# First modulation summed in four wide groups, first squares summed on TensorE, GpSimd's elementwise work moved to VectorE, in a hybrid decoder layer on eight cores

## The chip, the cores and the metric

The kernel runs on the 8 cores of one Trainium2 chip, on two dies of four cores. Each core computes one block of 128 tokens, with no exchange between cores: whatever a core needs of the earlier blocks it computes again. The time is device microseconds of the slowest core, the median of several executions. The engines are named as the profile names them: PE (TensorE), PEld (its weight loads), DVE (VectorE), ACT (ScalarE), POOL (GpSimd) and SP (the queue that issues nearly all loads).

## The reference

One decoder layer on 1024 tokens of width 1024, in float32:

```
ada = silu(c) @ w_ada + b_ada                       # w_ada 1024 x 6144: shift1, scale1, gate1, shift2, scale2, gate2
h = rms_norm(x, norm1_g) * (1 + scale1) + shift1
aq, ak, av, rq, rk, rv, rg = split(h @ w_in)        # w_in 1024 x 2816
attn = sliding_window_sink_attention(aq, ak, av)    # 8 heads of 64, two K/V heads, window 128, QK-norm
ret  = multiscale_retention(rq, rk, rv, rg)         # 4 heads of 128, chunks of 128, a running state
x = x + gate1 * (concat(attn, ret) @ w_out)
h = rms_norm(x, norm2_g) * (1 + scale2) + shift2
x = x + gate2 * (square(relu(h @ w_mlp1)) @ w_mlp2) # 1024 -> 4096 -> 1024
```

## The kernel before

Every large product is done in three passes on TensorE: a float32 operand is split into a rounded part `hi` (ACT copies it) and a remainder `lo = f - hi`, and `passes` adds hi*hi, hi*lo and lo*hi. So each piece of weight costs a copy on ACT and a subtraction on DVE or POOL before PE can use it. All engines run straight-line code in a fixed order, tied by semaphores; an instruction that waits holds everything behind it on its engine.

**First stage.** The retention state needs keys and values of all eight blocks. Blocks 0, 1 and 2 (`FIRST` = 3, 384 columns together) are projected at once, k-tile by k-tile (`KT` = 8 tiles of 128 rows of `w_in`). Ahead of that stand: the squares of x (ACT, L940), their sum over the tiles (DVE reductions into `ssf`, L1231, and two matmuls with ones, L567), the root (ACT) and its reciprocal (DVE, L1237); and the first modulation, shift1 and scale1. These are vector-by-matrix products: for tile k, `mod1_steps(k)` runs over eight row blocks of `w_ada` with a 256-column multiply-add each (L1148, L1151), in two accumulators in turn, `mod1_sum` adds the two (L1156), two one-column matmuls turn the sums into a column (`mod1_columns`, L578), and `mod1_column` (L1161 to L1164) makes shift1 and a1. Then ACT modulates x (`first_modulated`, L884 and L886), POOL makes `ht_lo` (L444) and `wkv_lo` (L441), and PE does the eighteen matmuls of the tile (`block_step`, L489, L491, L493). In PE's order, `mod1_columns(k + 2)` stands inside tile k, behind its first block. DVE scales tiles 0 to 3 of x, POOL tiles 4 to 7 (L448).

**Middle.** The projections of the own block (kv, q, rq, rg) alternate with the projections of blocks 3 to 7, into which attention and retention are hooked. Meanwhile DVE sums the second modulation and the gates: `mod2_row` (L1212) and `gate_row` (L1224), one multiply-add of 2048 columns for each 1 MB unit loaded. The units of `STREAM` (mod1, kv, `MIXED`, then w_out and the MLP) pass through four `raw` slots, in the MLP eight. SP issues a unit when the one before it in its slot has been read (`load`).

**Late.** w_out, the second norm, then the MLP, 32 MB of weights in halves of 128x1024, each with `weight_hi` on ACT and `weight_lo` on DVE. Halves listed in `POOL_LO` (six early ones, and every fifth in the MLP) have their `lo` made by POOL (L456). The `lo` part of a projected block is POOL's too (L464), but for block 3 (DVE, L1191).

## Time and profile before

| | |
|---|---|
| Time, median of 3 runs | 340.44 us (339.27 to 341.32) |
| Profiled execution, span of its slowest core | 340.3 us (its cores 334.4 to 340.3) |
| PE busy | 265.7 us (78%) |
| DVE busy | 260.7 us (77%) |
| ACT busy | 179.5 us (53%) |
| POOL busy | 107.7 us (32%) |
| DMA | 81.01 MB, 238 GB/s mean |

The profiled execution has its span as its time; it lies 0.1 us under the median of the runs. Busy shares are averages over stages that are limited by different things, so the rows further down are read by stage.

### The profile page before, as it was taken

To read this page: it belongs to the slowest core of one execution; us is meant where nothing else is said; L and a number is where in the kernel's file an instruction comes from. 1 tells how busy PE (TensorE), PEld (TensorE's weight loads), DVE (VectorE), ACT (ScalarE), POOL (GpSimd) and SP (SyncE) were. 2 spreads that over 40 slices of the span, in tenths; PEclk is the share of its full clock that TensorE was granted. 3 is DMA by queue.
4 is the path that set the end of the run, shared out by engine and by line. 5 is a ranking of instruction groups with operands and counts; after the bars stand their busy time and mean duration, and the time that the engine had idled before them with its cause. 6 is when DMAs were issued, how large, how long until landed. Compare 5 with 4: busy or idle time off the path is not lost.

```text
span 340.3 us, 4200 instructions; the slowest of 8 cores (334.4 to 340.3 us)
## 1 busy us (share of the span) xinstructions
PE 265.7 (78%) x1218; PEld 209.7 (62%) x1218; DVE 260.7 (77%) x294; ACT 179.5 (53%) x270; POOL 107.7 (32%) x55
## 2 busy tenths in 40 slices
PE   0315478669999769959999978959999977787785
PEld 0114356548978547737778756758887765565563
DVE  0699999984688497798795777955999584767793
ACT  2332222535775612965961166596976465646750
POOL 1024467448540910180542000021433321122220
PEclk9999759997999989999999999979999999999999
DMA  6988999995069956586579999996999998999301
GB/s 147 284 248 228 239 253 250 262 293 173 4 195 268 346 179 173 199 301 179 215 211 333 222 327 282 327 306 216 261 314 324 317 298 264 267 259 354 135 6 62
DMA packets 41774, 81.01 MB, mean 238 GB/s; under 512 B 1872, under 2 KB 19480, under 8 KB 40728
## 3 DMA queue, kind: packets, MB, share of 16 engines
q1 hardware_dynamic: 41408, 80.03, 77.5%
q0 software_dynamic: 240, 0.68, 0.7%
q8 instruction: 10, 0.16, 0.2%
q14 instruction: 12, 0.10, 0.1%
q10 hardware_dynamic: 104, 0.03, 0.1%
HBM read 80.22 MB, written 0.52 MB: 237 GB/s over the span
## 4 chain that ended last, share of the span: by engine, by line
PE 28%; DMA 23%; DVE 17%; issue 16%; ACT 10%; POOL 3%; SPq 1%; DVEq 0%; ACTq 0%; POOLq 0%
DMA raw<-in_w_mlp 13%; PE ps L489 9%; PE ps L493 8%; PE ps L491 8%; DMA raw<-in_w_ada 7%; DVE acc_k L1151 5%; ACT hi L870 3%; DMA raw<-in_w_out 3%; POOL ht_lo L464 2%; ACT ht_f L914 2%; DVE lo L1137 2%; DVE acc L1224 1%; ACT pr L998 1%; POOL lo L456 1%; DVE acc_k L1148 1%
## 5 line engine op out<-in xcount | busy, mean ns | idle before, releaser
L1137 DVE TENSOR_TENSOR lo<-raw,hi 128x1024 fp32r<-128x1024 f32 x68 | 95.1, 1430 | 28.5 <-ACT hi L870 28.5
L870 ACT ACTIVATE hi<-raw 128x1024 fp32r<-128x1024 f32 x86 | 86.2, 1053 | 39.6 <-DMA raw<-in_w_mlp 25.1
L456 POOL TENSOR_TENSOR lo<-raw,hi 128x1024 fp32r<-128x1024 f32 x18 | 47.2, 2624 | 120.1 <-ACT hi L870 120.1
L489 PE MATMUL ps<-wkv_hi,ht_hi 128*128 128x512 f32 x128 | 44.4, 430 | 7.8 <-POOL ht_lo L444 7.2
L493 PE MATMUL ps<-wkv_hi,ht_lo 128*128 128x512 f32 x128 | 42.0, 411 | 0.0
L491 PE MATMUL ps<-wkv_lo,ht_hi 128*128 128x512 f32 x128 | 41.8, 410 | 0.0
L464 POOL TENSOR_TENSOR ht_lo<-ht_f,ht_hi 128x512 fp32r<-128x512 f32 x8 | 21.9, 2762 | 51.4 <-ACT ht_hi L918 51.4
L1151 DVE SCALAR_TENSOR_TENSOR acc_k<-raw,ct,acc_k 128x256 f32<-128x256 f32 x48 | 37.1, 839 | 0.0
L489 PE MATMUL ps<-hi,h_hi 128*128 128x512 f32 x64 | 26.0, 406 | 8.4 <-DVE lo L1137 3.8
L489 PEld LDWEIGHTS ps<-wkv_hi,ht_hi 128*128 128x128 f32 x128 | 24.0, 204 | 13.0 <-issue 9.3
L493 PEld LDWEIGHTS ps<-wkv_hi,ht_lo 128*128 128x128 f32 x128 | 25.6, 200 | 5.8
L491 PEld LDWEIGHTS ps<-wkv_lo,ht_hi 128*128 128x128 f32 x128 | 25.5, 199 | 5.9
L489 PE MATMUL ps<-hi,hidt_hi 128*128 128x512 f32 x64 | 20.9, 397 | 6.2 <-DVE hidt_lo L1441 6.2
L493 PE MATMUL ps<-hi,h_lo 128*128 128x512 f32 x64 | 25.0, 391 | 0.0
L491 PE MATMUL ps<-lo,h_hi 128*128 128x512 f32 x64 | 24.9, 390 | 0.0
L884 ACT ACTIVATE ht_f<-ht_f,shift,a 128x384 f32<-128x384 f32 x8 | 5.6, 705 | 36.5 <-DVE a L1164 36.5
L1224 DVE SCALAR_TENSOR_TENSOR acc<-raw,ct,acc 128x2048 f32<-128x2048 f32 x8 | 21.6, 2706 | 4.0 <-DMA raw<-in_w_ada 3.7
L441 POOL TENSOR_TENSOR wkv_lo<-wkv_f,wkv_hi 128x1024 fp32r<-128x1024 f32 x8 | 19.6, 2449 | 11.7 <-ACT wkv_hi L874 11.7
L491 PE MATMUL ps<-lo,hidt_hi 128*128 128x512 f32 x64 | 20.4, 390 | 0.0
L493 PE MATMUL ps<-hi,hidt_lo 128*128 128x512 f32 x64 | 20.3, 389 | 0.0
L489 PEld LDWEIGHTS ps<-hi,h_hi 128*128 128x128 f32 x64 | 12.0, 188 | 13.1 <-issue 11.0
L578 PE MATMUL ps<-one,acc_k 128*128 128x1 f32 x32 | 5.4, 272 | 18.0 <-DVE acc_k L1156 15.1
(183 smaller groups left out, 465.2 us busy)
## 6 DMA issues: line engine op xcount, KB each, us to landing
raw<-in_w_mlp SPq DMA_DIRECT2D x32, 1024.0 KB, 18.8
raw<-in_w_ada SPq DMA_DIRECT2D x32, 512.0 KB, 9.6
raw<-in_w_ada SPq DMA_DIRECT2D x8, 1024.0 KB, 8.7
raw<-in_w_in SPq DMA_DIRECT2D x7, 1024.0 KB, 11.7
wkv_f<-in_w_in SPq DMA_DIRECT2D x8, 512.0 KB, 9.5
stg<-x_later SPq DMA_DIRECT2D x5, 512.0 KB, 9.3
raw<-in_w_out SPq DMA_DIRECT2D x4, 512.0 KB, 7.5
raw<-in_w_out SPq DMA_DIRECT2D x2, 1024.0 KB, 10.7
```

Source lines behind the costliest of these rows:

```text
L441: pool.tensor_tensor(wkv_lo[:, k, :], wkv_f[:, k, :], wkv_hi[:, k, :].bitcast(F32), ALU.subtract).then_inc(s_kvlo, 1)
L456: pool.tensor_tensor(lo_half(n), raw_half(n), hi_half(n).bitcast(F32), ALU.subtract).then_inc(s_plo, 1)
L464: pool.tensor_tensor(ht_lo[:, k, slot, :], ht_f[:, k, slot, :], ht_hi[:, k, slot, :].bitcast(F32), ALU.subtract).then_inc(s_hlo, 1)
L489: pe.matmul(b, thi, w, start=first, stop=False)
L491: pe.matmul(b, thi, w, start=False, stop=False)
L493: mm = pe.matmul(b, tlo, w, start=False, stop=last)
L870: act.activation(hi_half(n), raw_half(n), ACT.Copy).then_inc(s_whi, 1)
L884: act.activation(f, f, ACT.Identity, bias=shift1[:, k:k + 1], scale=a1[:, k:k + 1]).then_inc(s_ft, 1)
L914: h = act.activation(ht_f[:, k, slot, :], stg[:, s % 2, k, :], ACT.Identity, bias=shift1[:, k:k + 1], scale=a1[:, k:k + 1])
L1137: dve.tensor_tensor(lo_half(n), raw_half(n), hi_half(n).bitcast(F32), ALU.subtract).then_inc(s_wlo, 1)
L1151: dve.scalar_tensor_tensor(out=acc, in0=rows[:, r, :], scalar=ct[:, r:r + 1], in1=acc, op0=ALU.mult, op1=ALU.add).then_inc(s_acck, 1)
L1224: dve.scalar_tensor_tensor(out=acc1[:, :], in0=row, scalar=ct[:, r:r + 1], in1=acc1[:, :], op0=ALU.mult, op1=ALU.add).then_inc(s_acc1, 1)
```

## The change

1. The first modulation is summed in groups of two tiles (`GROUPS`). A unit of `mod1` is still 1 MB, but now holds four of the eight row blocks for 2 x 256 columns; a step of DVE is 512 columns wide, all eight steps go into one accumulator (each waits for the one before), and `mod1_sum` is gone. Two units make a group, and `mod1_columns(g)` is four one-column matmuls. In PE's order the columns of the next group stand inside the group's last tile, behind its second block.
2. The DVE reductions into `ssf` are gone; PE adds the squares with eight float32 matmuls of 384 columns instead of two.
3. POOL keeps its loads and one memset. `wkv_lo`, `ht_lo`, the scaling of tiles 4 to 7, every `weight_lo` and every `block_lo` are DVE's.
4. The order of loads in the first stage: both mod1 units of a group, then its two tiles of `w_in`, then (groups 2 and 3) a later block of x. On ACT the squares of block 4 move behind `weight_hi(1)`, and `root(3)` ahead of it.

```diff
+GROUPS = [(0, 2), (2, 4), (4, 6), (6, 8)]
-            for k in range(KT):
-                pool.wait_ge(s_kvhi, k + 1)
-                pool.tensor_tensor(wkv_lo[:, k, :], wkv_f[:, k, :], wkv_hi[:, k, :].bitcast(F32), ALU.subtract).then_inc(s_kvlo, 1)
-                pool.wait_ge(s_fhi, k + 1)
...
-            for j in range(2):
-                pe.wait_ge(s_ssk, j + 1)
-                mm = pe.matmul(ps[:, B_TURN, 0:FIRST * P], one[:, :], ssf[:, j, :, :].rearrange("p a b -> p (a b)"), start=(j == 0), stop=(j == 1))
+            for k in range(KT):
+                pe.wait_ge(s_sq, k // (KT // X_PARTS) + 1)
+                mm = pe.matmul(ps[:, B_TURN, 0:FIRST * P], one[:, :], ht_sq[:, k, :, :].rearrange("p a b -> p (a b)"), start=(k == 0),
+                               stop=(k == KT - 1))
...
+                        dve.wait_ge(s_acck, KT * g + r)
+                        dve.scalar_tensor_tensor(out=acc, in0=whole[:, cols(i, n)], scalar=ct[:, r:r + 1], in1=acc, op0=ALU.mult,
+                                                 op1=ALU.add).then_inc(s_acck, 1)
...
+            for g, (first, last) in enumerate(GROUPS):
+                kv_lo(first)
+                mod1_group(g)
+                if g + 1 < len(GROUPS):
+                    first_scaled(g + 1)
+                first_lo(first)
+                for k in range(first + 1, last):
+                    kv_lo(k)
+                    first_lo(k)
+                if g + 1 < len(GROUPS):
+                    if g + 2 == len(GROUPS):
+                        add_squares(3)
+                    for k in range(*GROUPS[g + 1]):
+                        mod1_steps(k)
```

DVE in the first stage. Before, the rows between the columns of one tile and those of the next (tile 3's steps, in the middle of the stage):

```order
L1148 TENSOR_SCALAR acc_k<-raw_134,ct 128x256 x2
L1151 SCALAR_TENSOR_TENSOR acc_k<-raw_134,ct,acc_k 128x256 x6
L1169 TENSOR_TENSOR ht_f<-ht_f,rinv_f 128x384
L1161 SCALAR_TENSOR_TENSOR scale_47<-ps,vec 128x1
L1163 TENSOR_TENSOR shift_46<-ps,vec 128x1
L1164 TENSOR_TENSOR a_48<-scale_47,vec 128x1
L1156 TENSOR_TENSOR acc_k<-acc_k 128x256
```

Now, from the steps of the second group to its last `ht_lo` (a group is two tiles):

```order
L1113 TENSOR_SCALAR acc_96<-raw_131,ct 128x512
L1116 SCALAR_TENSOR_TENSOR acc_96<-raw_131,ct,acc_96 128x512 x3
L1116 SCALAR_TENSOR_TENSOR acc_96<-raw_132,ct,acc_96 128x512 x4
L1139 TENSOR_TENSOR wkv_lo<-wkv_f,wkv_hi 128x1024
L1124 SCALAR_TENSOR_TENSOR scale_47<-ps,vec 128x2
L1126 TENSOR_TENSOR shift_46<-ps,vec 128x2
L1127 TENSOR_TENSOR a_48<-scale_47,vec 128x2
L1134 TENSOR_TENSOR ht_f<-ht_f,rinv_f 128x768
L1145 TENSOR_TENSOR ht_lo<-ht_f,ht_hi 128x384
L1139 TENSOR_TENSOR wkv_lo<-wkv_f,wkv_hi 128x1024
L1145 TENSOR_TENSOR ht_lo<-ht_f,ht_hi 128x384
```

The eight steps of a tile have become eight steps of two tiles, and the subtractions that POOL made stand between the groups.

DVE at the rg projection and block 5 (the middle), from the end of the first softmax (`pr`) on. Before:

```order
L1321 TENSOR_TENSOR pr<-pr,rd 128x1024
L1137 TENSOR_TENSOR lo_142<-raw_134,hi_147 128x1024
L1224 SCALAR_TENSOR_TENSOR acc_98<-raw_133,ct,acc_98 128x2048
L1137 TENSOR_TENSOR lo_142<-raw_134,hi_148 128x1024
L1212 SCALAR_TENSOR_TENSOR acc_97<-raw_132,ct,acc_97 128x2048
L1137 TENSOR_TENSOR lo_139<-raw_131,hi_149 128x1024
```

Now:

```order
L1300 TENSOR_TENSOR pr<-pr,rd 128x1024
L1101 TENSOR_TENSOR lo_140<-raw_132,hi_145 128x1024
L1167 TENSOR_TENSOR ht_lo<-ht_f,ht_hi 128x4x128
L1101 TENSOR_TENSOR lo_140<-raw_132,hi_146 128x1024
L1167 TENSOR_TENSOR ht_lo<-ht_f,ht_hi 128x4x128
L1200 SCALAR_TENSOR_TENSOR acc_97<-raw_131,ct,acc_97 128x2048
L1101 TENSOR_TENSOR lo_137<-raw_129,hi_147 128x1024
L1188 SCALAR_TENSOR_TENSOR acc_96<-raw_130,ct,acc_96 128x2048
L1101 TENSOR_TENSOR lo_137<-raw_129,hi_145 128x1024
```

Two `ht_lo` and one more `lo` have come in, and the gate row (the first row of 2048 columns) stands behind both `ht_lo`.

## Rows read from the trace of the kernel before

**Rows 1.** The page: span.

```profile
span 340.3 us, 4200 instructions; the slowest of 8 cores (334.4 to 340.3 us)
```

**Rows 2.** Stages: length, busy PE, PEld, DVE, ACT, POOL; clock; DMA share; GB/s.

```profile
45.00:55.00 10.00, 8.84 (x29) 7.29 (x30) 9.79 (x23) 4.16 (x6) 5.63 (x4) 0.61 0.95 250
85.00:95.00 10.00, 10.00 (x70) 9.34 (x69) 7.13 (x6) 7.61 (x14) 4.83 (x4) 1.00 0.01 3
105.00:120.00 15.00, 12.66 (x63) 10.08 (x61) 9.72 (x11) 10.35 (x18) 10.14 (x4) 1.00 0.95 310
250.00:280.00 30.00, 27.31 (x123) 21.84 (x122) 24.38 (x20) 19.57 (x23) 10.94 (x4) 1.00 0.97 312
```

**Rows 3.** DVE in order of time, first stage: start, us, what, [idle before].

```profile
17.34 0.62 DVE L1148 TENSOR_SCALAR acc_k<-raw,ct 128x256 f32<-128x256 f32 x2 [1.99 <-DMA raw<-in_w_ada]
17.87 2.46 DVE L1151 SCALAR_TENSOR_TENSOR acc_k<-raw,ct,acc_k 128x256 f32<-128x256 f32 x6
...
22.94 2.54 DVE L1237 RECIPROCAL rinv_f<-rms_f 128x384 f32<-128x384 f32 x1
...
26.06 0.15 DVE L1161 SCALAR_TENSOR_TENSOR scale<-ps,vec 128x1 f32<-128x1 f32 x1
26.32 0.16 DVE L1163 TENSOR_TENSOR shift<-ps,vec 128x1 f32<-128x1 f32 x1
...
53.61 6.10 DVE L1151 SCALAR_TENSOR_TENSOR acc_k<-raw,ct,acc_k 128x256 f32<-128x256 f32 x6
...
66.90 1.98 DVE L1178 TENSOR_REDUCE ssk<-sqj 128x128 f32<-128x1024 f32 x1
```

**Rows 4.** POOL in order of time, one tile of the first stage.

```profile
54.39 1.37 POOL L444 TENSOR_TENSOR ht_lo<-ht_f,ht_hi 128x384 fp32r<-128x384 f32 x1 [2.24 <-ACT ht_hi L886]
...
56.88 2.55 POOL L441 TENSOR_TENSOR wkv_lo<-wkv_f,wkv_hi 128x1024 fp32r<-128x1024 f32 x1
```

**Rows 5.** PE's longest wait in sum, whole span: us, times, longest.

```profile
PE ps L578 <- DVE acc_k L1156: 15.1, 5, 5.9
```

**Rows 6.** ACT in order of time, one tile; the first copy behind block 0.

```profile
60.20 0.71 ACT L884 ACTIVATE ht_f<-ht_f,shift,a 128x384 f32<-128x384 f32 x1 [5.00 <-DVE a L1164]
61.00 0.53 ACT L886 ACTIVATE ht_hi<-ht_f 128x384 fp32r<-128x384 f32 x1
...
62.38 1.04 ACT L874 ACTIVATE wkv_hi<-wkv_f 128x1024 fp32r<-128x1024 f32 x1
...
88.51 0.59 ACT L957 ACTIVATE rk<-ps 128x512 f32<-128x512 f32 x1
```

**Rows 7.** PE in order of time, first stage.

```profile
12.82 1.62 PE L567 MATMUL ps<-ssf,one 128*128 128x384 f32 x2 [8.90 <-DVE ssf L1231]
...
75.14 0.58 PE L578 MATMUL ps<-one,acc_k 128*128 128x1 f32 x4 [3.11 <-DVE acc_k L1156]
```

**Rows 8.** Groups of DVE and POOL by shape: busy us, mean ns, idle before.

```profile
L1137 DVE TENSOR_TENSOR lo<-raw,hi 128x1024 fp32r<-128x1024 f32 x68 | 95.1, 1430 | 28.5 <-ACT hi L870 28.5
L1151 DVE SCALAR_TENSOR_TENSOR acc_k<-raw,ct,acc_k 128x256 f32<-128x256 f32 x48 | 37.1, 839 | 0.0
L456 POOL TENSOR_TENSOR lo<-raw,hi 128x1024 fp32r<-128x1024 f32 x18 | 47.2, 2624 | 120.1 <-ACT hi L870 120.1
```

**Rows 9.** DVE in order of time, the middle.

```profile
118.07 4.21 DVE L1224 SCALAR_TENSOR_TENSOR acc<-raw,ct,acc 128x2048 f32<-128x2048 f32 x1 [3.74 <-DMA raw<-in_w_ada]
122.21 1.21 DVE L1137 TENSOR_TENSOR lo<-raw,hi 128x1024 fp32r<-128x1024 f32 x1
...
187.07 2.34 DVE L1224 SCALAR_TENSOR_TENSOR acc<-raw,ct,acc 128x2048 f32<-128x2048 f32 x1
```

**Rows 10.** SP's issues in order of time.

```profile
53.05 2.21 SPq L379 DMA_DIRECT2D raw<-in_w_ada  x2
...
94.42 0.34 SPq L384 DMA_DIRECT2D raw<-in_w_ada  x1
```

**Rows 11.** The mod1 loads (L379), issue to landing.

```profile
DMA to landing us min/median/max: 8.3/10.0/12.6
```

More of the change, by code:

```diff
@@ L97, with group_of, mod1_read @@
     LOADED.append(16 * sum(transfers(STREAM[_m]) for _m in range(_n + 1) if RAW_SLOT[_m] == RAW_SLOT[_n]))
-MOD1_STEPS = KT + 1
-POOL_LO = [1, 3, 5, 7, 9, 13] + [n for n in range(FIRST_UP, N_HALVES - 4) if n % 5 == 1]
-def lo_count(n):
-    if n in POOL_LO:
-        return POOL_LO.index(n) + 1
-    return n + 1 - sum(m < n for m in POOL_LO)
+GROUPS = [(0, 2), (2, 4), (4, 6), (6, 8)]
+def group_of(u):
+    g = next(i for i, (first, last) in enumerate(GROUPS) if first <= u < last)
+    first, last = GROUPS[g]
+    per = KT // (last - first)
+    return g, u - first, range((u - first) * per, (u - first + 1) * per)
+def mod1_read(u):
+    g, _, rows = group_of(u)
+    return KT * g + rows[-1] + 1
 def shape_constants(core):
@@ L407, in _ @@
                 sp.dma_start(ht_f[:, x_part(j), :, :], xt_first[:, x_part(j), :, :]).then_inc(s_xf[j], 16)
-            load(("mod1", 0))
-            for k in range(KT):
-                sp.dma_start(wkv_f[:, k, :], w_in_k[:, k, COL_RKV:COL_RKV + D]).then_inc(s_wkv[k], 16)
-                for ahead in ((1, 2) if k == 0 else (k + 2,)):
-                    if ahead < KT:
-                        load(("mod1", ahead))
-                if k in (2, 4):
-                    load_x(3 + k // 4)
+            for g, (first, last) in enumerate(GROUPS):
+                for k in range(first, last):
+                    load(("mod1", k))
+                for k in range(first, last):
+                    sp.dma_start(wkv_f[:, k, :], w_in_k[:, k, COL_RKV:COL_RKV + D]).then_inc(s_wkv[k], 16)
+                if g >= 2:
+                    load_x(1 + g)
             load(("kv", 0))
@@ L876, in first_modulated @@
             def first_modulated(k):
-                if k < KT // 2:
-                    act.wait_ge(s_fsv, k + 1)
-                else:
-                    act.wait_ge(s_fsp, k + 1 - KT // 2)
-                act.wait_ge(s_mod1, k + 1)
+                g = next(i for i, (first, last) in enumerate(GROUPS) if first <= k < last)
+                act.wait_ge(s_fsv, g + 1)
+                act.wait_ge(s_mod1, g + 1)
                 f, hi = (t[:, k, :, :].rearrange("p a b -> p (a b)") for t in (ht_f, ht_hi))
@@ new lines, in mod1_group @@
+            def mod1_group(g):
+                first, last = GROUPS[g]
+                w = last - first
+                dve.wait_ge(s_col1, g + 1)
+                link(dve.scalar_tensor_tensor(out=scale1[:, first:last], in0=ps[:, g % 2, w:2 * w], scalar=1.0,
+                                              in1=vec[:, V_SCALE1 + first:V_SCALE1 + last], op0=ALU.add, op1=ALU.add))
+                dve.tensor_tensor(shift1[:, first:last], ps[:, g % 2, 0:w], vec[:, V_SHIFT1 + first:V_SHIFT1 + last], ALU.add).then_inc(s_colr, 1)
+                dve.tensor_tensor(a1[:, first:last], scale1[:, first:last], vec[:, V_N1 + first:V_N1 + last], ALU.mult).then_inc(s_mod1, 1)
@@ new lines, in first_scaled, with kv_lo @@
+            def first_scaled(g):
+                first, last = GROUPS[g]
+                f = ht_f[:, first:last, :, :].rearrange("p k s t -> p k (s t)")
+                by = rinv_f[:, :, :].rearrange("p a b -> p (a b)").unsqueeze(1).broadcast_to([P, last - first, FIRST * P])
+                dve.tensor_tensor(f, f, by, ALU.mult).then_inc(s_fsv, 1)
+            def kv_lo(k):
+                dve.wait_ge(s_kvhi, k + 1)
+                dve.tensor_tensor(wkv_lo[:, k, :], wkv_f[:, k, :], wkv_hi[:, k, :].bitcast(F32), ALU.subtract).then_inc(s_kvlo, 1)
```

180 lines of the change are left out of this document (69 added, 111 removed).

## The prediction

> **What bounds the kernel now.** I read the stages first, then the engines in order of time, then the waits. The slowest core spans 340.3 us [rows 1], 0.1 us under the median of the runs.
>
> The kernel has three stages. In the first, VectorE has no free time: 9.79 of 10 us busy from 45 to 55 us, with GpSimd busy for 5.63 and the DMA at a share of 0.95 [rows 2]. TensorE's longest wait in sum, 15.1 us, is for `mod1_sum` [rows 5]. But VectorE's time is not its own work. Six multiply-adds of 256 columns take 2.46 us while GpSimd is idle and 6.10 us from 53.61 on, when GpSimd works through its `ht_lo`, its scaling and its `wkv_lo` (54.39 to 59.4) [rows 3, 4]. The 48 of them sum to 37.1 us [rows 8]; at 0.41 each they would be 19.7. So 17 us of VectorE's 60 in this stage is time lost beside GpSimd.
>
> The stage ends when TensorE has the first three blocks, seen at ScalarE's first copy of block 0's result, at 88.5 us [rows 6]. The last columns come at 75.14, and eight block steps of six matmuls follow [rows 7]: 12.8 us, 1.6 each, a part of them at the lower clock. The DMA stands still meanwhile (3 GB/s from 85 to 95 us [rows 2]), since all four slots are held; it starts again when kv has been used, at 94.42 [rows 10]. So what the first stage gains, everything behind it can gain.
>
> In the middle VectorE's order and the loads take turns: a gate row waits 3.74 us for its data, and the `lo` behind it starts at 122.21 [rows 9]. The MLP is fed by the DMA: share 0.97 at 312 GB/s, VectorE busy 24.38 of 30 us [rows 2].
>
> **The first stage, step by step.** A multiply-add costs 0.41 us at 256 columns (2.46 / 6) and 2.34 at 2048 [rows 3, 9], 1.08 ns a column. From this line 384 columns are 0.55, 512 are 0.69, 768 are 0.95 and 1024 are 1.2; I take it for the subtractions and the scaling too. Waiting for the step before costs more: `scale` lasts 0.15 and its waiting successor starts 0.26 after it, 0.11 behind its end, where unwaited steps start 0.09 before it (17.34 + 0.62 against 17.87) [rows 3]. With 0.17 to 0.20 for that, a step is 0.86. The first step of a group, a multiply, is 0.6. **Eight steps: 0.6 + 7 x 0.86 = 6.6 us**, for two tiles; before, one tile took from 3.1 to 6.7.
>
> Behind the steps: four column matmuls, twice the 0.58 of two [rows 7], with two crossings of 0.1, beside which `kv_lo` (1.2) runs; then `scale`, `shift`, `a1`, 0.5. So a1 is ready 1.85 after the steps. ScalarE's modulate and copy end 1.4 later (0.71, 0.53 and the gap [rows 6]), `ht_lo` runs from 1.55 to 2.1 after a1. The second tile's `wkv_hi` (1.04 [rows 6]) ends at 2.4, `wkv_lo` at 3.7, the second `ht_lo` at 4.2. The scaling of the next two tiles is under the first wait. **A group is 6.6 + 1.85 + 4.2 = 12.7 us**; before, two tiles took up to 14.6.
>
> Written out: steps from 17.3 [rows 3], 23.9 end of group 0's; reciprocal 2.54 [rows 3], scaling 0.95, `kv_lo` 1.2 and `a1` 0.5 give a1 at 29.2; the next at 41.9 and 54.6; then the square sums of block 3 (1.98 [rows 3]) stand in between, a1 of group 3 at 69.3. Tile 6 can start 2.2 later, 71.5, and tiles 6 and 7 are six block steps of 1.6: **81.1 instead of 88.5, 7.4 us earlier**. The one term of much weight that is not in the trace is the waited step: 0.69 below and 0.9 above move the end by 21 x 0.17 = 3.6 us down or 1 us up. I take 0.86, as its two parts have rows. If TensorE goes cold ahead of tile 6, six steps cost up to 2 us more.
>
> **The squares on TensorE.** The two reductions go (they ended when TensorE's matmuls began). One such float32 matmul, with weight load, takes 1.62 us [rows 7]; eight of them take at most 13 us and, without the reductions ahead of them, start some 3 us before the 12.82 of now, so they end by 22.8, some 6 us later than now, and sooner where the loads overlap. That is hidden, if only just: VectorE reaches the reciprocal only at 23.9, and the root is between. If that cover went, it would cost up to 3 us, the whole chain behind it being VectorE's. 
>
> **VectorE's new load behind it.** It takes over 18 halves of 1.2 us, which take GpSimd 2.62 each, and the `ht_lo` of blocks 4 to 7; in return its own mean `lo` of 1430 ns [rows 8] should fall to 1.2, 16 us over 68 of them. The load on VectorE is therefore about even. What costs is order. (a) In the q projection its halves 3 and 5 and the squares of block 4 now stand in VectorE's order, and ScalarE does those squares earlier: q ends about 1.9 us later behind the first blocks. The rq projection waits for a gate row's data anyway (3.74 us [rows 9]); there I expect it to be absorbed, since that transfer is bounded by the bytes ahead of it. (b) In block 5, `ht_lo` waits for ScalarE inside VectorE's order, so `gate_row(2)` and `mod2_row(3)` end 4 to 5 us later and gate 3 is issued later. It lands about when its row comes up. (c) Its half 13 comes at about the same time, as GpSimd's slow one went. I take 1.0 us for all three; the bounds are 0 and 5.
>
> The MLP stays with the loads: nothing, or up to 2.5 us gained where TensorE waited for a `lo`.
>
> **Sum**: 340.3 - 7.4 + 1.0 = 333.9; with the 0.1 between the profiled execution and the median, **334.0 us**.
>
> **The rivals.**
> (1) *The loads set the pace of the first stage.* The last mod1 unit was issued at 53.05 and takes 8.3 to 12.6 us [rows 10, 11], so it landed near 64. Now its data is wanted at 64 as well. In its favour: the DMA share of 0.95 at 250 GB/s [rows 2], against it that one block of x (0.5 MB, 2 us) stands behind it now. Then each group waits 1 to 1.5 us: 3.5 us of the gain goes, 337.5.
> (2) *The loads go faster.* Rows of `w_ada` are now read 256 columns at a time. At the same share of 0.95 the DMA moves 250 GB/s in the first stage and 310 from 105 to 120 us, with other units [rows 2]. If mod1's 8 MB came at 310, they would take 27 us instead of 34. With units early, the first group's second unit is never waited for, and with VectorE's relief in the MLP worth its 2.5 us the time is 329.5. 
> (3) *The change doesn't pass through.* The first stage ends early, but VectorE's in-order waits for ScalarE in the middle (two for each of blocks 4 to 7) hold up rows, whose slots hold up the next loads. Each can cost up to the 2.3 us of one half of `modulate`; if three of them reach the chain, 7 us are given back: 340.
> (4) *Slower: VectorE is the bound of the middle and of the MLP.* One mechanism: every `lo` is behind one queue in which something waits for ScalarE or TensorE. In the MLP this is 12 more halves, 14 us in 115. It decides if VectorE's relief from GpSimd's traffic does not come (the 6.10 us are then from another cause, such as the loads). Then the `lo` stay at 1.43, 18 of them and eight `ht_lo` add 32 us, of which VectorE's idle time (6 of 30 us in the MLP [rows 2]) takes two thirds: 10 us on the path against 4 gained, 346. Against it: the 2.46 at 17.87 were taken with the DMA fully busy and GpSimd idle.
>
> **How the numbers follow.** Forecast (331.5 to 336) 0.55; (1) 0.14; (2) 0.13; (3) 0.10; (4) 0.08. About 0.5% (1.7 us) is what a measurement of this kernel can tell from no change. Faster: all of the first and second cases and most of (1), 0.82; same 0.09 from (3) and a little of (1); slower 0.09. The range takes in (1) and (2), 329.5 to 338.5, and leaves out (3) and (4).
>
> **What the profile after would show.** The multiply-adds of 512 columns at 0.74 us each in busy time, 0.86 from start to start, none over 1; a1 of the four groups near 29, 42, 55 and 69; VectorE idle for about 1 us twice a group, ended by ScalarE; the copy of block 0 at 81; the first gate load at 87; VectorE's `lo` at 1.22 mean; the first w_out load 6 to 7 us earlier than before; from there the same length. Wrong would be: VectorE's idle time in the first stage ended by DMA (rival 1), a first w_out load as late as before (rival 3), `lo` still at 1.4 (rival 4).

## The result, and the profile after

The changed kernel takes 344.98 us (median of 5 runs, 342.89 to 345.88) against 340.44: a ratio of 1.0123 [1.0072, 1.0173]. Forecast were 334.0 us and 82% for faster; it is slower, outside the range. Three later measurements of the same file, on other chips beside the kernel before, gave 1.0049 [1.0001, 1.0098], 0.9990 [0.9962, 1.0019] and 1.0025 [0.9988, 1.0062]. So the part that belongs to the kernel is between nothing and 1.2%, and nowhere is there the 1.9% of gain. Ratios leave out runs with a disturbed die, medians don't.

Spans and granted clocks of the profiled execution, the first thing to look at:

```profile
core: us from the first to the last instruction, mean granted TensorE clock
core 0: 343.2 us, clock 0.865
core 3: 335.3 us, clock 0.859
core 4: 338.8 us, clock 0.884
core 7: 342.1 us, clock 0.865
```

(The lines of four cores; in the profile before they lie at 0.93 to 0.96.) The stages of [rows 2] on core 0, with the same columns:

```profile
45.00:55.00 10.00, 7.42 (x32) 5.55 (x30) 8.22 (x13) 3.79 (x6) 0.00 (x0) 1.00 0.96 320
85.00:95.00 10.00, 10.00 (x62) 9.10 (x62) 9.24 (x9) 9.91 (x18) 0.00 (x0) 0.81 0.25 84
105.00:120.00 15.00, 15.00 (x68) 12.78 (x66) 13.64 (x15) 10.26 (x18) 0.00 (x0) 0.81 0.80 257
250.00:280.00 30.00, 27.75 (x128) 22.80 (x128) 22.88 (x23) 18.77 (x23) 0.00 (x0) 1.00 0.95 319
```

VectorE is no longer full in the first stage (8.22 of 10 instead of 9.79), GpSimd is silent, and the loads run at 320 GB/s instead of 250. A new thing stands in the clock column: 0.81. From 80 to 200 us it is a matter of the core:

```profile
80.00:200.00 120.00, 114.97 (x511) 94.72 (x510) 95.59 (x96) 65.14 (x121) 0.00 (x0) 0.80 0.67 206
```
```profile
80.00:200.00 120.00, 102.75 (x513) 82.10 (x512) 94.28 (x96) 64.67 (x121) 0.00 (x0) 0.99 0.67 206
```

The first row is core 0, the second core 5: the same 511 to 513 matmuls take 115.0 us of TensorE and 102.8. Cores 0 to 3 are all in it until about 225 us; from 200 us on cores 4 to 7 are (0.81 from 240 to 320), and cores 0 to 3 back at 1.00. The Trainium skill, TensorE: Matmul & The Clock Gate, Part 1, names such a third level, 13/16 of the clock for a whole die under a limit on current; that the four cores of a die go together in this execution agrees with it. In another (c4, last section) only two cores of a die are in it, which doesn't agree, and there the measurement decides.

VectorE in order of time, core 0, what answers to [rows 3]: start, us, what, [idle before]:

```profile
15.99 0.49 DVE L1113 TENSOR_SCALAR acc<-raw,ct 128x512 f32<-128x512 f32 x1 [14.63 <-DMA raw<-in_w_ada]
16.59 2.46 DVE L1116 SCALAR_TENSOR_TENSOR acc<-raw,ct,acc 128x512 f32<-128x512 f32 x3
23.53 3.31 DVE L1116 SCALAR_TENSOR_TENSOR acc<-raw,ct,acc 128x512 f32<-128x512 f32 x4 [4.48 <-DMA raw<-in_w_ada]
26.77 2.54 DVE L1209 RECIPROCAL rinv_f<-rms_f 128x384 f32<-128x384 f32 x1
29.41 0.96 DVE L1134 TENSOR_TENSOR ht_f<-ht_f,rinv_f 128x768 f32<-128x768 f32 x1
...
31.76 0.15 DVE L1127 TENSOR_TENSOR a<-scale,vec 128x2 f32<-128x2 f32 x1
...
36.66 5.89 DVE L1116 SCALAR_TENSOR_TENSOR acc<-raw,ct,acc 128x512 f32<-128x512 f32 x7
...
44.28 0.15 DVE L1127 TENSOR_TENSOR a<-scale,vec 128x2 f32<-128x2 f32 x1
```

The waited steps are what was forecast (5.89 / 7 = 0.84). But the group's second unit is not there: VectorE stands 4.48 us between the third and the fourth step, on all eight cores 4.1 to 5.5. The groups by shape, against [rows 8]:

```profile
L1101 DVE TENSOR_TENSOR lo<-raw,hi 128x1024 fp32r<-128x1024 f32 x86 | 101.6, 1221 | 27.1 <-ACT hi L837 27.1
L1116 DVE SCALAR_TENSOR_TENSOR acc<-raw,ct,acc 128x512 f32<-128x512 f32 x28 | 21.0, 751 | 7.3 <-DMA raw<-in_w_ada 4.5
```

TensorE and ScalarE at the end of the first stage, against [rows 6, 7]:

```profile
8.39 8.02 PE L533 MATMUL ps<-ht_sq,one 128*128 128x384 f32 x16 [4.62 <-ACT ht_sq L905]
...
70.32 1.20 PE L547 MATMUL ps<-one,acc 128*128 128x1 f32 x8 [3.84 <-DVE acc L1116]
...
74.47 1.03 PE L455 MATMUL ps<-wkv_hi,ht_hi 128*128 128x512 f32 x2 [0.35 <-DVE ht_lo L1145]
...
84.53 0.30 PE L575 MATMUL ps<-hi,ht_hi 128*128 128x256 f32 x1
```
```profile
84.43 1.05 ACT L858 ACTIVATE sqj<-stg 128x1024 f32<-128x1024 f32 x1
85.38 1.05 ACT L837 ACTIVATE hi<-raw 128x1024 fp32r<-128x1024 f32 x1
86.33 0.59 ACT L923 ACTIVATE rk<-ps 128x512 f32<-128x512 f32 x1
```

The squares' sums end at 16.4 us. Tile 6 starts at 74.47 and kv's first matmul, which follows the last block step, at 84.53. The copy that the prediction took for the stage's end comes 1.8 us behind that now, since ScalarE does block 4's squares first. It is a poor mark. kv's first matmul is the better one, and it is used below, taken at the start of its weight load (0.2 us ahead of the matmul itself).

### The profile page after: what moved, and what is told of

Its sections match the earlier page's. It is cut to its first block, busy times and chain, and to the rows that moved or that the text cites. A ratio compares the mean times of both kernels' runs of the same rounds, so it can differ in the third digit from the quotient of the medians.

```text
span 343.2 us, 4115 instructions; the slowest of 8 cores (335.3 to 343.2 us)
## 1 busy us (share of the span) xinstructions
PE 286.4 (83%) x1230; PEld 228.8 (67%) x1230; DVE 246.1 (72%) x282; ACT 179.2 (52%) x270; POOL 4.2 (1%) x9
## 4 chain that ended last, share of the span: by engine, by line
PE 45%; DMA 22%; DVE 12%; ACT 10%; issue 6%; SPq 3%; DVEq 0%; ACTq 0%
PE ps L455 13%; PE ps L457 12%; PE ps L459 12%; DMA raw<-in_w_mlp 12%; DMA raw<-in_w_ada 5%; DVE acc L1116 4%; ACT hi L837 3%; DMA raw<-in_w_out 3%; DVE lo L1101 3%; DMA raw<-in_w_in 3%; ACT ht_f L879 2%; SPq L405 1%; PE ps L510 1%; DVE acc L1200 1%; ACT ht_f L849 1%
## 5 line engine op out<-in xcount | busy, mean ns | idle before, releaser
L1101 DVE TENSOR_TENSOR lo<-raw,hi 128x1024 fp32r<-128x1024 f32 x86 | 101.6, 1221 | 27.1 <-ACT hi L837 27.1
L455 PE MATMUL ps<-wkv_hi,ht_hi 128*128 128x512 f32 x128 | 47.0, 453 | 8.6 <-DVE ht_lo L1145 8.6
L459 PE MATMUL ps<-wkv_hi,ht_lo 128*128 128x512 f32 x128 | 44.4, 432 | 0.0
L457 PE MATMUL ps<-wkv_lo,ht_hi 128*128 128x512 f32 x128 | 44.4, 432 | 0.0
L1116 DVE SCALAR_TENSOR_TENSOR acc<-raw,ct,acc 128x512 f32<-128x512 f32 x28 | 21.0, 751 | 7.3 <-DMA raw<-in_w_ada 4.5
L1200 DVE SCALAR_TENSOR_TENSOR acc<-raw,ct,acc 128x2048 f32<-128x2048 f32 x8 | 18.8, 2347 | 0.2 <-DVE nsink L1243 0.2
L547 PE MATMUL ps<-one,acc 128*128 128x1 f32 x32 | 5.1, 280 | 15.8 <-DVE acc L1116 15.8
L879 ACT ACTIVATE ht_f<-stg,shift,a 128x128 f32<-128x128 f32 x40 | 16.4, 483 | 1.6 <-DVE stg L1161 1.6
L455 PEld LDWEIGHTS ps<-hi,hidt_hi 128*128 128x128 f32 x64 | 11.8, 191 | 8.2 <-issue 6.0
L547 PEld LDWEIGHTS ps<-one,acc 128*128 128x128 f32 x32 | 4.9, 233 | 17.4 <-issue 17.4
```

What stands on the lines that cost most here:

```text
L455: pe.matmul(b, thi, w, start=first, stop=False)
L457: pe.matmul(b, thi, w, start=False, stop=False)
L459: mm = pe.matmul(b, tlo, w, start=False, stop=last)
L547: mm = pe.matmul(ps[:, g % 2, m:m + 1], acc0[:, cols(2 * first + m)], one[:, 0:1], start=True, stop=True)
L879: h = act.activation(ht_f[:, k, slot, :], stg[:, s % 2, k, :], ACT.Identity, bias=shift1[:, k:k + 1], scale=a1[:, k:k + 1])
L1101: dve.tensor_tensor(lo_half(n), raw_half(n), hi_half(n).bitcast(F32), ALU.subtract).then_inc(s_wlo, 1)
```

## Where the time went

Each mark was read on all eight cores. "Median core" is the fifth smallest of the eight values. Before is the mean of two profiled executions (median cores), after the mean of four:

| from ... to, us | before | after | difference | forecast |
|---|---|---|---|---|
| start to kv's first matmul | 86.6 | 85.9 | -0.7 | -7.4 |
| to the scaled q (`qn`) | 18.5 | 21.7 | +3.2 | +1.9, given back later |
| to the first w_out load | 80.0 | 80.0 | 0 | +1.0 with the row above |
| to `x1` (first half of xown) | 33.2 | 34.5 | +1.4 | 0 |
| to the end of the output's arithmetic | 117.3 | 112.4 | -4.9 | 0 to -2.5 |

So three terms were off, two against the forecast and one in its favour, and the sum of the row differences is -1.0 for the median core. The traces spread, most of all in the last row: 116.9 and 117.7 before, 116.0, 110.0, 112.7 and 111.0 after. And over all executions on chips B and D the mean core of the changed kernel is 1.0 us longer, not shorter (338.0 against 337.0, 336.2 against 335.2). So the -1.0 says no more than "about nothing".

What is timed is the slowest core. There the granted clock comes in. Of each run the mean clock and the span of every core are known:

| chip | kernel | cores at a clock of .90 or less | their mean span | that of the others |
|---|---|---|---|---|
| first | after | 24 of 40 | 340.6 | 334.8 |
| B | before | 21 of 232 | 343.2 | 336.4 |
| B | after | 25 of 104 | 341.5 | 336.9 |
| D | before | 26 of 280 | 340.9 | 334.6 |
| D | after | 30 of 96 | 338.9 | 335.0 |

On B and D the other cores are 0.4 to 0.5 us longer than those before, 9% of the cores before and 28% after are lowered (.90 or less, rounded), and a lowered one is 4 to 7 us longer. On chip D that is 0.31 x 3.9 = 1.2 us after and 0.09 x 6.3 = 0.6 before: 0.6 of the 1.0 us by which the mean over all cores is longer. The limit of .90 hardly matters there: 7 of the 712 values lie between .885 and .91. On chip C nearly all cores of both kernels are at .90 or less, and the ratio is 0.999.

The price also shows inside the first profile. From 240 to 300 us cores 4 to 7 are at 0.81, and there TensorE has no idle time left. Core 5, then core 3:

```profile
240.00:300.00 60.00, 60.00 (x240) 50.07 (x239) 48.59 (x48) 40.67 (x48) 0.00 (x0) 0.81 0.97 313
240.00:300.00 60.00, 56.93 (x257) 46.70 (x256) 51.20 (x50) 42.79 (x49) 0.00 (x0) 0.99 0.97 313
```

From `x1` to the end cores 4 to 7 take 116.0 to 116.5 us and cores 1 to 3 take 111.6 to 112.5. Core 0 takes 118.2 at 1.00, which this doesn't explain.

## The experiments

Every kernel ran beside the kernel before on its chip: e1 to e4 on chip A, c0, c1, e5, e6 on B, c2, e8, e10, e11 on C, c3, c4, e12, e13 on D, c5 and e14 on E. Theories: the squares' matmuls cost through the clock (A, later S); the first stage is late by the wait for a unit (W) or by the loads as such (L); a gain isn't passed on (M); the order in the middle costs (O).

**e1, the squares back.** The changed kernel with the squares added by VectorE:

```diff
-                pe.wait_ge(s_sq, k // (KT // X_PARTS) + 1)
-                mm = pe.matmul(ps[:, B_TURN, 0:FIRST * P], one[:, :], ht_sq[:, k, :, :]...)
+                pe.wait_ge(s_ssk, j + 1)
+                mm = pe.matmul(ps[:, B_TURN, 0:FIRST * P], one[:, :], ssf[:, j, :, :]...)
```

> The changed kernel, with the first squares again reduced on VectorE (two reductions and two matmuls with ones). Theory A: the granted clock of 0.81, which a whole die of the changed kernel shows for about 150 us, is set off by the eight float32 matmuls that all cores run at once near 9 to 20 us. Then it is gone here: mean clocks of 0.93 to 0.96 on all cores as before the change, and a time of 334 to 336 us. Theory B: it comes from the load of everything behind (TensorE, VectorE and DMA busy at once with fewer gaps); then one or both dies still show mean clocks of 0.79 to 0.88, and the time stays at 343 to 346 us. Theory C (no clock effect: VectorE's order in the middle costs the time): 344 us at any clock.

339.48 us, ratio 1.0029 [0.9987, 1.0072]; 12 of 88 cores lowered, before 18 of 184. kv's first matmul at 84.8 in the median core, last a1 at 73.6: even without the squares the first stage has hardly gained. That part of the loss has nothing to do with the squares.

**e2, the squares alone.** The kernel before with only the eight matmuls in place of VectorE's two sums.

> The kernel before, with the first squares summed by eight float32 matmuls on TensorE, and nothing else changed. Theory A (the matmul burst sets off the clock of 0.81): mean clocks of 0.79 to 0.88 on at least one die, 348 to 352 us. Theory B (the load behind): clocks of 0.93 to 0.96 and 340 us, since VectorE reaches the reciprocal no sooner.

342.55 us, 1.0082 [1.0045, 1.0120]. The mean over all cores and runs is 2.9 us longer, with only 4 of 64 cores lowered. But in the median core of its trace kv's first matmul is at 85.8, the first w_out load at 184.1 and the end at 334.5, against 86.5, 185.2 and 334.8 in the kernel before. Only from the first w_out load to `x1` it is longer: 34.7 us against 32.7 and 33.6 in the two traces of the kernel before. Where most of its 2.9 us are I can't say.

**e3, the late work back on GpSimd.** The changed kernel, with the late `lo` of 18 halves and of blocks 4 to 7 on GpSimd as before.

> The changed kernel, with GpSimd making the 18 halves' lo and the ht_lo of blocks 4 to 7 again, as before; the first stage stays as changed. Theory B in the form that the density of the middle and the MLP matters: clocks back at 0.93 to 0.96 and about 335 us. Theory A: clocks as in the changed kernel, 344 to 347 us. Theory C (VectorE's in-order waits in the middle and the MLP cost the time): the time falls to about 334 us at whatever clock.

347.19 us, 1.0148 [1.0038, 1.0258] from four runs, 12 of 32 cores lowered. VectorE's `lo` in the MLP is at 1494 ns again (1221 in the changed kernel), and `x1` to the end takes 114.0 us in the median core, between before and after. Taking the late work back does not make the kernel faster.

**e4, the late work alone.** The kernel before with only that work on VectorE.

> The kernel before, with only the late elementwise work (18 halves' lo, the ht_lo of blocks 4 to 7) moved from GpSimd to VectorE in the changed kernel's order; the first stage is as before. Theory B in the form of density: one die at least at mean clocks of 0.79 to 0.88 and 345 to 350 us. Theory A: clocks of 0.93 to 0.96, 338 to 341 us. Theory C: slower than before by 5 us or more at clocks of 0.93 to 0.96.

340.53 us, 1.0012 [0.9972, 1.0051]. In the median core kv's first matmul comes at 85.8, `x1` at 221.6 and the end at 332.7, so `x1` to the end is 111.1 us where before has 117.3. It gives back 2.3 us from the first w_out load to `x1` (35.5 against 33.2), and 1.3 to `qn` (19.8 against 18.5).

**c0, the kernel before again**, for a second trace of it.

> The kernel before, unchanged, for a trace that stands beside those of this chip. All theories: 339 to 341 us, granted clocks of .94 to .96 on most cores, reciprocal key copy (rk) at 86 to 88 us in the median core, last write of the output's first half at 333 to 335. If the median core is at 331 here, the gain of the kernel with the squares back in the MLP (331.1) was one of the chip, not of the kernel.

345.08 us in one run on chip B, where the kernel before has a median of 343.11. kv's first matmul 86.6, `qn` 105.1, first w_out load 185.0, `x1` 218.6, end 336.3: every stage within 0.9 us of the first trace. So the MLP's gain is the kernel's and not the chip's.

**c1, the changed kernel again.**

> The changed kernel, unchanged, on the chip of the experiments. Theory A (the squares' matmuls bring stretches at a granted clock of 0.81): over half of the cores have a mean granted clock under .90, and the time is 343 to 346 us, as in the first measurement. Rival B (the first measurement had a bad chip): few cores under .90, and 339 to 341 us.

345.09 us, 1.0049 [1.0001, 1.0098]; 25 of 104 cores lowered against 21 of 232. Between theory and rival: less than the first time, but not gone.

**e5, the burst without its use.** e1 with the eight matmuls beside it, their result overwritten.

```diff
+            for k in range(KT):
+                pe.wait_ge(s_sq, k // (KT // X_PARTS) + 1)
+                pe.matmul(ps[:, B_TURN, 0:FIRST * P], one[:, :], ht_sq[:, k, :, :]..., start=(k == 0), stop=(k == KT - 1))
             for j in range(2):
                 pe.wait_ge(s_ssk, j + 1)
```

> The changed kernel with the squares added by VectorE again (339.5 us) and, beside that, the eight float32 matmuls over the squares on TensorE as in the changed kernel, their result overwritten and used by nobody: TensorE works as in the changed kernel, all other engines as in the 339.5 us kernel. Theory A (TensorE's work in the first 17 us is what costs, through the clock granted afterwards): 343 to 346 us, with a good part of the cores at mean granted clocks under .90. Rival B (what costs is the other order of VectorE, ScalarE and the loads once VectorE's two sums are gone): 339 to 340.5 us, clocks as without them.

343.65 us, 1.0000 [0.9957, 1.0043]; 12 of 96 cores lowered. TensorE did the burst, 7.2 us of it:

```profile
9.31 7.21 PE L535 MATMUL ps<-ht_sq,one 128*128 128x384 f32 x16 [4.55 <-ACT ht_sq L910]
```

Theory A falls in its simple form: the same early work on TensorE does not by itself bring the lowered cores of the changed kernel (12 of 96; c1 beside it has 25 of 104).

**e6, one-pass squares.** The changed kernel with `ht_sq` and the ones as float32r; the sum of squares is rounded more coarsely.

```diff
-        ht_sq = at("ht_sq", [KT, FIRST, P], HT)
+        ht_sq = at("ht_sq", [KT, FIRST, P], HT, F32R)
...
+            dve.tensor_copy(one_r[:, :], one[:, :]).then_inc(s_ones, 1)
```

> The changed kernel with the squares and the ones held as float32r, so that each of the eight matmuls over 384 columns is one short pass (0.16 to 0.32 us, estimated from a float32r matmul of 512 columns of this kernel at 0.22 us) instead of one of about 1 us: the order of all engines as in the changed kernel, TensorE's work in the first 17 us a quarter of it. The sum of squares is rounded more coarsely. Theory A: time as with the squares on VectorE or better, 337 to 340 us, few cores under .90. Rival B (order): 343 to 346 us, as the changed kernel.

342.72 us, 0.9963 [0.9924, 1.0003]; 12 of 96 lowered. A matmul takes 0.49 us (x6 in 2.92, x2 in 0.98), not 0.16 to 0.32, against 1.0 in float32. It looked like support for A, and c3 was made to see.

**c2, the changed kernel a third time.**

> The changed kernel once more, as a base for the three beside it, since two measurements on two chips gave 1.012 and 1.005 of the time before. Theory (more cores lowered): 1.005 to 1.012 again, and a larger share of its cores with a mean granted clock under .90 than of the kernel before. Rival (both were chance): 1.000, and the same share as before. Reciprocal key copy (rk) at 87 to 89 us in the median core.

340.23 us, 0.9990 [0.9962, 1.0019]. On this chip 280 of 280 cores of the kernel before are at .90 or less, and 94 of 96 of this one. Where the kernel before is lowered as well, the changed one loses nothing.

**e8, a narrow first group.** e1 with the first group cut in two.

```diff
-GROUPS = [(0, 2), (2, 4), (4, 6), (6, 8)]
+GROUPS = [(0, 1), (1, 2), (2, 4), (4, 6), (6, 8)]
```

> The changed kernel with the squares added by VectorE, and the first of the four groups cut in two of one tile each (256 columns of all eight rows), so that the first unit to land is a whole group. Theory W (the first stage is late because VectorE waits 4 to 6 us for the group's second unit): the last a1 comes 4 to 5 us earlier (69 to 70 us in the median core instead of 73.6), rk at 82.5 to 84; the time 3 to 4.5 us lower than with the squares on VectorE alone, 0.988 to 0.993 of the time before. Rival L (the loads set the pace of the first stage): later groups wait for their own units, the last a1 at 72 or later, time as with the squares back (1.00). Rival M (a gain there isn't passed on through the middle): rk at 83, time 1.00.

342.55 us, 1.0032 [0.9995, 1.0068]; last a1 72.9, kv's first matmul 84.2. The wait of 4 to 6 us is gone (under 1 us is left), but only 0.6 us of the stage with it:

```profile
15.64 0.35 DVE L1114 TENSOR_SCALAR acc<-raw,ct 128x256 f32<-128x256 f32 x1
16.11 4.02 DVE L1117 SCALAR_TENSOR_TENSOR acc<-raw,ct,acc 128x256 f32<-128x256 f32 x7
```

Waited steps of 256 columns take 4.02 / 7 = 0.57 each. The next groups start at 26.78 and 35.55, so one narrow group took 11.1 us with the reciprocal in it and the other 8.8, for one tile each; a wide group takes 12.5 for two. None of the three theories had reckoned with that price.

**e10, units ahead of x.** e6 with the four loads of x behind the first two units.

> The changed kernel with one-pass squares (a run before gave 0.996 of the time before, last a1 at 73.7 us, rk at 87.1 in the median core), and the loads of the first two modulation units ahead of the four loads of x instead of behind them; no other edit. Theory W: VectorE finds both units landed by about 13 us and does the eight steps without a wait, then waits for x's square sums; first a1 at 25 to 28 us instead of 32, last a1 at 67 to 70, rk at 81 to 83.5. If that is passed on, time 0.980 to 0.988 of the time before; rival M: 0.996 as its base. Rival L: last a1 at 72 or later.

338.81 us, 0.9937 [0.9904, 0.9970]; last a1 72.4, kv's first matmul 83.8. VectorE finds the first unit 5 us earlier, then waits for the root:

```profile
11.44 0.48 DVE L1116 TENSOR_SCALAR acc<-raw,ct 128x512 f32<-128x512 f32 x1 [9.75 <-DMA raw<-in_w_ada]
12.04 2.46 DVE L1119 SCALAR_TENSOR_TENSOR acc<-raw,ct,acc 128x512 f32<-128x512 f32 x3
17.92 3.32 DVE L1119 SCALAR_TENSOR_TENSOR acc<-raw,ct,acc 128x512 f32<-128x512 f32 x4 [3.42 <-DMA raw<-in_w_ada]
27.25 2.55 DVE L1214 RECIPROCAL rinv_f<-rms_f 128x384 f32<-128x384 f32 x1 [6.01 <-ACT rms_f L911]
```

The number is what rival L expected, the reason isn't: later groups waited for no unit. The wait moved to x.

**e11, the reciprocal in the wait.** e6 with reciprocal and first scaling between the first group's two units.

```diff
-            for k in range(*GROUPS[0]):
-                mod1_steps(k)
+            mod1_steps(0)
             dve.wait_ge(s_rms, 1)
             dve.reciprocal(rinv_f...)
             first_scaled(0)
+            mod1_steps(1)
             dve.wait_ge(s_vec, 1)
```

> The changed kernel with one-pass squares, and VectorE's reciprocal and the first scaling moved between the first group's two units, into its wait of 4 to 5 us for the second one; no other edit. Theory W: 3.5 us (2.55 and 0.96) leave the path behind the second unit, so first a1 at 28.5 instead of 32, last a1 at 70 to 70.5 instead of 73.7, rk at 83.5 to 84. Time 0.986 to 0.990 of the time before if passed on; rival M: 0.996 as its base; rival L: last a1 at 72 or later.

337.50 us, 0.9923 [0.9884, 0.9962]. Last a1 at 71.1 and kv's first matmul at 82.2, where the changed kernel beside it (c2) has 73.9 and 85.5; the first w_out load comes 2.7 us earlier, the time is 2.7 us less (the one-pass squares are a second difference to c2; e13 has the edit alone). Theory W, and M falls: what the first stage gains arrives. Only 32 of its 96 cores, and 27 of e10's, are at .90 or less, where c2 has 94. Part of that is the start: from 20 to 38 us core 0 has a granted clock of 0.51 in c2 and 1.00 in e11, so on this chip the count alone says little of the stretches at 0.81.

**c4, the changed kernel a fourth time.**

> The changed kernel, on one chip with the three others, as their base. By the three measurements so far (1.012, 1.005, 0.999) 0.998 to 1.012 of the time before; kv's first matmul at 85 to 86.5 us in the median core, and VectorE's wait for the first group's second unit at 4 to 5.5 us.

341.30 us, 1.0025 [0.9988, 1.0062]; kv's first matmul 85.2, the wait 3.9 to 5.4 us on the eight cores.

**c3, one-pass squares again.**

> The one-pass squares again, as the base of e11 and e12 on one chip with them. Theory S (the float32 matmuls of the squares cost by themselves): 0.995 to 0.998 of the time before and 0.4 to 0.9% below the changed kernel beside it. Rival (chance, and cores at a lower granted clock): within 0.3% of the changed kernel beside it.

341.13 us, 1.0006 [0.9968, 1.0044], 22 of 96 cores lowered; c4 beside it has 30. The two differ by 0.2%, within both intervals: the rival, and theory S is not shown.

**e13, the same edit as e11 on the changed kernel itself.**

> The changed kernel with one edit: reciprocal and first scaling moved between the first group's two units. The float32 squares stay, so the root is ready at about 19.5 us and the reciprocal still fits into the wait. Theory W: kv's first matmul at 82 to 82.5 us in the median core instead of 85.5, and 2.5 to 3 us less than the changed kernel beside it (0.991 to 0.993 of it). If theory S holds, it is 0.4 to 0.9% behind the same edit on one-pass squares (e11: 0.992 of the time before). Rival M: no less than the changed kernel.

339.95 us, 0.9938 [0.9895, 0.9981]; kv's first matmul 81.7 against 85.2 in c4.

```profile
15.38 2.46 DVE L1116 SCALAR_TENSOR_TENSOR acc<-raw,ct,acc 128x512 f32<-128x512 f32 x3
17.76 2.54 DVE L1208 RECIPROCAL rinv_f<-rms_f 128x384 f32<-128x384 f32 x1
20.41 0.96 DVE L1134 TENSOR_TENSOR ht_f<-ht_f,rinv_f 128x768 f32<-128x768 f32 x1
23.23 3.32 DVE L1116 SCALAR_TENSOR_TENSOR acc<-raw,ct,acc 128x512 f32<-128x512 f32 x4 [1.86 <-DMA raw<-in_w_ada]
26.47 1.22 DVE L1139 TENSOR_TENSOR wkv_lo<-wkv_f,wkv_hi 128x1024 fp32r<-128x1024 f32 x1
```

(Core 2.) The unit lands when it did (23.2; on the cores of c4 23.3 to 25.0), but nothing of the 3.5 us is left behind it. The time is 1.4 us below that of c4 beside it, and the mean over all cores and runs 2.4 (333.8 against 336.2). 30 of 96 cores are lowered as in c4, and it gains all the same.

**e12, the last group split as well.** e11 with `(6, 7), (7, 8)` for `(6, 8)`.

> One-pass squares, the reciprocal in the wait, and the last group of two tiles split in two groups of one, so that three block steps are left behind the last a1 instead of six. Theory F (the finish is what the wide group gives back): last a1 at 72 to 73.5 us instead of 71.1, since two narrow groups take VectorE 1 to 2 us more, but kv's first matmul at 79.5 to 81 instead of 82.2; time 0.985 to 0.989 of the time before. Rival: the two narrow groups cost as much as they give, kv's first matmul at 82 or later, 0.992 as e11.

341.36 us, 0.9998 [0.9956, 1.0040]; last a1 76.8, kv's first matmul 84.7. Two narrow groups cost VectorE 5.7 us more (76.8 - 71.1), and three block steps fewer save 3.2. The rival, by more than it said.

**c5, e13 again, and e14, the middle as before.** e14 is e13 with six halves' `lo` and blocks 4 to 7 on GpSimd again and VectorE's old order ahead of q; the MLP as changed.

```diff
+POOL_LO = [1, 3, 5, 7, 9, 13]
...
-            weight_lo(1)
+            weight_lo(2)
             dve.wait_ge(s_misc, 32)
             add_squares(4)
             keys(1)
-            weight_lo(2)
+            mod2_row(0)
             keys(2)
-            weight_lo(3)
             block_lo(3, 0)
             weight_lo(4)
             block_lo(3, 1)
-            weight_lo(5)
-            mod2_row(0)
...
```

> e13 again, as the base of e14 on its chip: 0.990 to 0.998 of the time before (0.994 measured once); kv's first matmul at 81.5 to 82.5 us, first output load at 183 to 184, first bn_stats at 203.5 to 204.5 in the median core.

> e13 (the changed kernel with the reciprocal in the wait) with the middle as before: six halves' lo and the lo of blocks 4 to 7 on GpSimd again, VectorE's order ahead of the q projection as before; the MLP's lo all on VectorE as changed. Theory O (VectorE's order in the middle costs, GpSimd's silence in the MLP gains): from kv's first matmul to the first output load 99 to 100 us instead of 101 to 101.5, to the first bn_stats 117.5 to 118.5 instead of 121 to 122; from x1 to the end as e13 (112); time 0.984 to 0.990 of the time before, 1.5 to 3 us below e13 beside it. Rival K (clock and chance): both stretches as e13, time within 0.3% of it. Rival G (GpSimd's traffic in the middle costs VectorE as much as the order does): first output load and bn_stats as e13 or later, time as e13 or 1 to 3 us above it.

c5: 338.32 us, 0.9887 [0.9835, 0.9939]. e14: 340.32 us, 0.9956 [0.9925, 0.9988], 2.0 us above it. From kv's first matmul to the first w_out load are 103.4 us in e14 and 101.0 in c5. Theory O's numbers don't come, rival G's do: GpSimd's silence is worth something in the middle too. From 84 to 186 us on core 1, VectorE's `lo` takes 1835 ns in e14 and 1221 in c5, and a row of 2048 columns 2.6 to 2.7 us for 2.35. The q projection's 3.2 us are not had back by giving GpSimd its work (21.0 us from kv's first matmul to `qn` against 21.6; ScalarE's new order and block 4's squares on VectorE behind it stay). Die 1 of e14's trace is at .85, so its stretches are a little long. And e14 is not the middle of before: 103.4 us stand against 98.4 and 98.7 in the traces of before, and in block 5 a `lo` still stands ahead of gate row 2 and another ahead of `mod2_row(3)`, which stood behind them. So what of the order costs how much isn't shown.

## Why the prediction was wrong, step by step

**The steps and the group: right but for the columns, below.** A waited step of 512 columns was put at 0.86 and is 0.84; a group's period was put at 12.7 and is 12.5 on core 0 (31.76 to 44.28), 12.5 to 13.5 on the eight cores. (The bounds of the waited step were multiplied by 21; on the path as written stand 28, group 0's seven too.)

**The start: the step that failed.** The prediction had "steps from 17.3, 23.9 end of group 0's". It took both units of the first group as landed. They were not: [rows 3] already had a wait of 1.99 us for the first unit alone at 17.34, and the second is another 1 MB behind it, with 1 MB of `w_in` issued next. From one wait's end to the other (15.99, 23.53) are 7.5 us, and in them the DMA moves 2.30 MB at 306 GB/s. 0.61 MB of these are on GpSimd's queue, which loads constants at that time. The steps end at 26.8, and everything behind is 2.6 us late on core 0: a1 at 31.8 for 29.2. On core 7, which the prediction's rows are from, it is 3.4 (32.6). e13 shows that cause: with the reciprocal inside the wait the stage ends 3.5 us earlier, and the time falls with it. It shows it for 3.5 us, about half of the 7.4; e13 is still at 0.994 of the time before, where 0.981 was forecast.

**The columns: under-sized.** By the last group core 7 is 5.3 us late (74.6 for 69.3; the eight cores 72.0 to 74.6). The further 1.9 us are waits of VectorE. The four column matmuls were put at 1.16 us, nearly all of it beside `kv_lo`. On core 7:

```profile
72.31 1.84 PE L547 MATMUL ps<-one,acc 128*128 128x1 f32 x8 [3.92 <-DVE acc L1116]
```
```profile
45.77 0.16 DVE L1124 SCALAR_TENSOR_TENSOR scale<-ps,vec 128x2 f32<-128x2 f32 x1 [1.26 <-PE ps L547]
74.26 0.16 DVE L1124 SCALAR_TENSOR_TENSOR scale<-ps,vec 128x2 f32<-128x2 f32 x1 [1.07 <-PE ps L547]
```

Ahead of the last group's columns TensorE has been idle for 3.9 us and they take 1.84; six of the eight cores wait 1.07 us for them. The first line's wait has another reason: there TensorE is still busy with the block steps ahead of the columns, and only cores 6 and 7 wait over 1 us.

**The finish.** Six block steps behind the last a1 were put at 9.6 us and take 10.1 (74.47 to 84.53), a pair of matmuls 0.86 us apart at first and then 0.52, where core 7 of the kernel before has 0.45 at a clock of 1.00. That part held. But the mark was the copy of `rk`, and its 88.5 was core 7's; the median core had 86.8. After, the copy is at 87.7. A term of -7.4 was taken from the one core whose first stage was the longest. On core 7 kv's first matmul comes at 86.2 instead of 88.4, 2.2 us earlier.

**The squares: hidden, as said.** The eight matmuls take 8.0 us where 13 was the bound. They end at 16.4 where 22.8 was the bound; the root is ready at 18.4, the reciprocal comes at 26.8. Whether they cost by themselves stayed open: e2 says 0.8%, and e5 and c3 show no such cost.

**The middle: 1.0 us expected, 4.5 measured** (3.2 to `qn`, 1.4 to `x1`), inside the bounds of 0 to 5 that were given. The q part was put at 1.9 and absorbed by the row that waits for data. It is 3.2 and wasn't absorbed; e4, with the late work alone, has 1.3 of it. The load on VectorE was called about even, but by the prediction's own prices it isn't: 18 `lo` of 1.2 us and eight `ht_lo` of 0.7 are 27 us, against 16 given back. Measured, all its `lo` together went from 95.1 us to 101.6.

**The MLP: 0 expected, -4.9 measured.** `lo` fell from 1499 ns to 1221 there:

```profile
L1137 DVE TENSOR_TENSOR lo<-raw,hi 128x1024 fp32r<-128x1024 f32 x42 | 61.5, 1499 | 19.7 <-ACT hi L870 19.7
```
```profile
L1101 DVE TENSOR_TENSOR lo<-raw,hi 128x1024 fp32r<-128x1024 f32 x55 | 64.6, 1221 | 13.2 <-ACT hi L837 13.2
```

(From 240 to 330 us: the kernel before, core 7, and c4, core 0.) 55 halves now cost VectorE little more than 42 did. In all twenty traces `x1` to the end takes 114.0 to 117.7 us in the median core where GpSimd works in the MLP (before, c0, e2, e3) and 108.9 to 116.0 where it doesn't, and e4 has 111.1 with the late work alone moved. So the move of the late work shortens the MLP; by which wait is only argued. "The MLP stays with the loads" named one bound of two: TensorE also waited there for VectorE and GpSimd. Its longest waits from 225 us on, the kernel before on core 7, then c4 on core 0:

```profile
PE ps L489 <- DVE hidt_lo L1441: 6.2, 5, 1.7
PE ps L489 <- DVE lo L1137: 3.8, 5, 1.9
PE ps L489 <- POOL lo L456: 2.7, 3, 1.5
```
```profile
PE ps L455 <- DVE hidt_lo L1427: 5.0, 4, 1.5
PE ps L455 <- DVE lo L1101: 2.2, 2, 1.4
```

The two cores make the contrast large: the other seven cores of the kernel before have 3.7 to 5.8 us of waits for a `lo`, and cores 0 to 3 of c4 have 2.2 to 5.6. The loads stay a bound in both, with a DMA share of 0.97 before and 0.95 after from 250 to 280 us.

The Trainium skill, SBUF — State Buffer, SBUF: two separate sides, has VectorE and GpSimd share a port pair under an exclusive lock when the VectorE instruction has two inputs in SBUF and GpSimd's reads SBUF. The 1499 and 1221 ns of the same instruction agree with it.

**What had no place in the prediction: the clock of 0.81.** It was not among the terms or the rivals. The slowest core of each of the first five executions was a lowered one (in one of them all eight were).

**The rivals.** Rival 1's sign came, VectorE's wait ended by the DMA, but at the first group's second unit; for the units of the later groups VectorE waits on no core. Of rival 2 the faster loads came (from 20 to 64 us 300 GB/s on core 0, against 240 on core 7 of the kernel before and 268 on core 0 of c0), but no gain from them. Rival 3's sign came too: the first w_out load is as late as before (its median core 186.9 us in the first profile, 185.2 before), and its 340 us is what the later measurements come to. But the first stage had little to pass on, and e11 and e13 show that a real gain there is passed on. Rival 4 had the sign and nearly the time (346), by a mechanism that did not happen: VectorE's relief did come.

**What stays open.** Why 28% of the changed kernel's cores are lowered and 9% of the other's. The early burst (e5: 12 of 96), its size (c3: 22 against 30 of 96) and the late work alone (e4: 14 of 80) do not bring it out by themselves, and chips differ: on C nearly every core is lowered with either kernel. Where e2's 2.9 us are is open too.

## What to carry over

When a first unit of work is made of two transfers, the landing of the second is a term of its own: take the row that shows the wait for the first, add all the bytes that the DMA moves in between, those of other queues too, and look for work of the same engine that can stand in the gap. Two instructions moved into it made a change of 1.003 on one chip into 0.994 (0.989 on another, where the changed kernel wasn't run), with e10 and e11 the fastest of the versions here. Read a stage's length on all cores; the slowest core's is not the one that the next profile will show.
